# Mixed token shares per core, one shared inner band matrix, and a new order of the first products, in an 8-core pooling + MLP layer

## The diff under test

Every core now takes 256 tokens of the first sequence and 64 of the second, so that its tiles 0 and 1 lie inside one sequence and its tile 2 holds 32 tokens of the first and 64 of the second. Every core and tile shares one inner band matrix (the same in all cores); 32 columns per core and window (8 at each end of the two shares) come as small edge bands. The band of tile 2 is put together on GpSimd by four copies. The loads of the bands of tiles 1 and 2 are gone, the gains load after the pooling weights 0 and 1, and pooling weight 3 loads before the turned tokens. Tile 0's band is scaled in three instructions on two engines; tile 2's squares are summed on ScalarE alone. The low part of pooling weight 1 moves from GpSimd to VectorE. TensorE does the pooling products of all four windows and then the MLP quarters. Eleven warm-up products stand where there were thirteen.

```diff
-WARM_UP = 13
+WARM_UP = 11
@@ loads
             load_rows(0)
-            load_band(0)
-            sp.dma_start(gain[:, :, :], gains).then_inc(gain_in, 16)
+            sp.dma_start(inner[:, :, :], inner_band).then_inc(inner_in, 16)
+            sp.dma_start(edges[:, :, :], edge_bands).then_inc(edges_in, 16)
             load_rows(1)
             load_rows(2)
-            load_band(1)
-            load_band(2)
             load_pool_w(0)
             load_pool_w(1)
+            sp.dma_start(gain[:, :, :], gains).then_inc(gain_in, 16)
             load_pool_w(2)
             load_w(0)
+            load_pool_w(3)
             load_turned(0)
-            load_pool_w(3)
             load_turned(1)
@@ scalar
-            nc.scalar.activation(band_x[:, 0, :, :], band[:, 0, :, :], ACT.Copy,
-                                 scale=rs_x[:, 0:1]).then_inc(band_scaled[0], 1)
+            nc.scalar.activation(band_x[:, 0, 0:2, EDGE:], inner[:, 0:2, EDGE:], ACT.Copy,
+                                 scale=rs_x[:, 0:1]).then_inc(first_scaled_act, 1)
...
-            nc.scalar.activation(junk[:, HALF:D + 1], x_rows[:, LAST_TILE, HALF:D + 1], ACT.Square, scale=D ** -0.5,
+            nc.scalar.activation(junk[:, :], x_rows[:, LAST_TILE, :], ACT.Square, scale=D ** -0.5,
                                  accum_out=ms_x[:, LAST_TILE:TILES]).then_inc(ms_x_done[LAST_TILE], 1)
...
             split_pooled(1)
+            split_w(0)
             split_pooled(2)
-            split_w(0)
+            split_pool_w(3)
             split_pooled(3)
             split_h2(0)
-            split_pool_w(3)
             split_w(1)
@@ vector
+            nc.vector.tensor_scalar(band_x[:, 0, :, 0:EDGE], edges[:, :, 0:EDGE], rs_x[:, 0:1], None,
+                                    ALU.mult).then_inc(first_scaled_dve, 1)
+            nc.vector.tensor_scalar(band_x[:, 0, 2:4, EDGE:], inner[:, 2:4, EDGE:], rs_x[:, 0:1], None,
+                                    ALU.mult).then_inc(first_scaled_dve, 1)
             dve.wait_ge(x_in[1], 16)
             nc.vector.scalar_tensor_tensor(junk_dve[:, :], x_rows[:, 1, :], 1.0 / D, x_rows[:, 1, :], ALU.mult,
                                            ALU.mult, accum_out=ms_x[:, 1:2]).then_inc(ms_x_done[1], 1)
-            dve.wait_ge(x_in[LAST_TILE], 16)
-            dve.wait_ge(ms_x_done[1], 1)
-            nc.vector.scalar_tensor_tensor(junk_dve[:, 0:HALF], x_rows[:, LAST_TILE, 0:HALF], 1.0 / D,
-                                           x_rows[:, LAST_TILE, 0:HALF], ALU.mult, ALU.mult,
-                                           accum_out=ms_x[:, TILES:TILES + 1]).then_inc(ms_x_done[LAST_TILE], 1)
             scale_band(1)
             scale_band(2)
             split_pool_w(0)
+            split_pool_w(1)
@@ gpsimd
+            root(0)
+            pool.wait_ge(inner_in, 16)
+            pool.wait_ge(edges_in, 16)
+            nc.gpsimd.tensor_copy(last_band[:, :, 0:END - EDGE],
+                                  inner[:, :, 0:END - EDGE]).then_inc(last_band_made, 1)
...
+            root(1)
+            root(2)
...
-            split_pool_w(1)
             split_pool_w(2)
+            split_pool_w(3)
             split_w(0)
-            split_pool_w(3)
             split_w(1)
@@ tensor
-            pool_out(0)
-            pool_out(1)
-            pool_out(2)
-
-            for u, w in ((0, 0), (None, 3), (0, 1), (1, 0), (1, 1), (0, 2), (1, 2), (0, 3), (1, 3)):
-                if u is None:
-                    pool_out(w)
-                    continue
+            for w in range(WINDOWS):
+                pool_out(w)
+
+            for u, w in ((0, 0), (1, 0), (0, 1), (1, 1), (0, 2), (1, 2), (0, 3), (1, 3)):
                 pe.wait_ge(h2_lo_done, CT * (w + 1))
                 pe.wait_ge(*w_ready(u))
                 part(u, range(w * CT, (w + 1) * CT))
```

More of the change, by code:

```diff
@@ L32 @@
 FT = F // P
+PARTS = tuple(n // CORES for n in SEQS)
 OUT = P - 2 * HALO
-OUT_AT = list(range(0, T, OUT))
-OUT_N = [min(OUT, T - at) for at in OUT_AT]
+OUT_AT = [0, OUT, 2 * OUT]
+OUT_N = [OUT, OUT, T - 2 * OUT]
 TILES = len(OUT_AT)
 LAST_TILE = TILES - 1
+END = PARTS[0] - 2 * OUT
+assert END + 2 * HALO + PARTS[1] + 2 * HALO == P
+EDGE = 8
+EDGES = 4
 TOK_AT = [min(at, T - P) for at in range(0, T, P)]
@@ L60, with build @@
 PIECES = ((0, 1), (1, 2), (2, 4), (4, 6), (6, 7), (7, 8))
-WARM_UP = 13
+WARM_UP = 11
 TAIL_CLOCK = 5
-def build(nc, x_tiles, x_turned, bands, gains, pool_w, weights, ident_in, out):
+def build(nc, x_tiles, x_turned, inner_band, edge_bands, gains, pool_w, weights, ident_in, out):
     f32 = mybir.dt.float32
@@ L81, in room @@
                 return rooms.enter_context(nc.sbuf_tensor(name, shape, dt))
-            band = room("band", [P, TILES, WINDOWS, OUT])
+            inner = room("inner", [P, WINDOWS, OUT])
+            edges = room("edges", [P, WINDOWS, EDGES * EDGE])
+            last_band = room("last_band", [P, WINDOWS, T - 2 * OUT])
             band_x = room("band_x", [P, TILES, WINDOWS, OUT])
@@ L121, in build @@
         warm = sb("warm", [P, 1])
-        ms_x = sb("ms_x", [P, TILES + 1])
-        me_last = sb("me_last", [P, 1])
+        ms_x = sb("ms_x", [P, TILES])
         rs_x = sb("rs_x", [P, TILES])
@@ L149, in build @@
         x_in = [sem(f"x_in{i}") for i in range(TILES)]
-        band_in = [sem(f"band_in{i}") for i in range(TILES)]
+        inner_in = sem("inner_in")
+        edges_in = sem("edges_in")
         pw_in = [sem(f"pw_in{w}") for w in range(WINDOWS)]
@@ L156, in build @@
         ms_x_done = [sem(f"ms_x_done{i}") for i in range(TILES)]
-        me_last_done = sem("me_last_done")
+        last_band_made = sem("last_band_made")
         rs_x_done = sem("rs_x_done")
+        first_scaled_act = sem("first_scaled_act")
+        first_scaled_dve = sem("first_scaled_dve")
         band_scaled = [sem(f"band_scaled{i}") for i in range(TILES)]
@@ L215, in load_rows @@
                 sp.dma_start(x_rows[:, i, 0:D], x_tiles[i]).then_inc(x_in[i], 16)
-            def load_band(i):
-                sp.dma_start(band[:, i, :, :], bands[i]).then_inc(band_in[i], 16)
             load_rows(0)
-            load_band(0)
-            sp.dma_start(gain[:, :, :], gains).then_inc(gain_in, 16)
+            sp.dma_start(inner[:, :, :], inner_band).then_inc(inner_in, 16)
+            sp.dma_start(edges[:, :, :], edge_bands).then_inc(edges_in, 16)
             load_rows(1)
             load_rows(2)
-            load_band(1)
-            load_band(2)
             load_pool_w(0)
             load_pool_w(1)
+            sp.dma_start(gain[:, :, :], gains).then_inc(gain_in, 16)
             load_pool_w(2)
             load_w(0)
+            load_pool_w(3)
             load_turned(0)
-            load_pool_w(3)
             load_turned(1)
@@ L304, in _ @@
                                  accum_out=ms_x[:, 0:1]).then_inc(ms_x_done[0], 1)
-            act.wait_ge(band_in[0], 16)
+            act.wait_ge(inner_in, 16)
             act.wait_ge(rs_x_done, 1)
-            nc.scalar.activation(band_x[:, 0, :, :], band[:, 0, :, :], ACT.Copy,
-                                 scale=rs_x[:, 0:1]).then_inc(band_scaled[0], 1)
+            nc.scalar.activation(band_x[:, 0, 0:2, EDGE:], inner[:, 0:2, EDGE:], ACT.Copy,
+                                 scale=rs_x[:, 0:1]).then_inc(first_scaled_act, 1)
             act.wait_ge(x_in[LAST_TILE], 16)
             act.wait_ge(ms_x_done[0], 1)
-            nc.scalar.activation(junk[:, HALF:D + 1], x_rows[:, LAST_TILE, HALF:D + 1], ACT.Square, scale=D ** -0.5,
+            nc.scalar.activation(junk[:, :], x_rows[:, LAST_TILE, :], ACT.Square, scale=D ** -0.5,
                                  accum_out=ms_x[:, LAST_TILE:TILES]).then_inc(ms_x_done[LAST_TILE], 1)
@@ L355, in scale_band @@
             def scale_band(i):
-                dve.wait_ge(band_in[i], 16)
+                if i < LAST_TILE:
+                    unscaled = inner[:, :, :]
+                else:
+                    dve.wait_ge(last_band_made, 4)
+                    unscaled = last_band[:, :, :]
                 dve.wait_ge(rs_x_done, i + 1)
-                nc.vector.tensor_scalar(band_x[:, i, :, :], band[:, i, :, :], rs_x[:, i:i + 1], None,
+                nc.vector.tensor_scalar(band_x[:, i, :, 0:OUT_N[i]], unscaled, rs_x[:, i:i + 1], None,
                                         ALU.mult).then_inc(band_scaled[i], 1)
@@ L418, in _ @@
             dve.wait_ge(const_set, CONSTS)
+            dve.wait_ge(inner_in, 16)
+            dve.wait_ge(edges_in, 16)
+            dve.wait_ge(rs_x_done, 1)
+            nc.vector.tensor_scalar(band_x[:, 0, :, 0:EDGE], edges[:, :, 0:EDGE], rs_x[:, 0:1], None,
+                                    ALU.mult).then_inc(first_scaled_dve, 1)
+            nc.vector.tensor_scalar(band_x[:, 0, 2:4, EDGE:], inner[:, 2:4, EDGE:], rs_x[:, 0:1], None,
+                                    ALU.mult).then_inc(first_scaled_dve, 1)
             dve.wait_ge(x_in[1], 16)
@@ L478, in _, with root @@
```

(67 more changed lines are left out.)

## The program it belongs to

```python
def rms_norm(x, g):
    y = x * lax.rsqrt(jnp.mean(x * x, axis=-1, keepdims=True) + EPS)
    return y * g

def pool_mixer(h, w, scale):            # windows (2, 4, 8, 16), 256 channels each
    for g, win in enumerate(POOL_WINDOWS):
        lo = jnp.maximum(t - win // 2, 0)
        hi = jnp.minimum(t + win // 2, S)
        mean = (cs[hi] - cs[lo]) / (hi - lo)       # cs: running sum over tokens
        outs.append(mean - h[:, :, sl])
    return jnp.einsum('bsgc,gce->bsge', d, w).reshape(B, S, D) * scale

x = x + pool_mixer(rms_norm(x, norm_mix_g), pool_w, pool_scale)
h = rms_norm(x, norm_mlp_g)
a = jax.nn.relu(h @ w_up)
x = x + (a * a) @ w_down
return rms_norm(x, final_norm_g)
```

## Where the time went without the edit

| what | value |
|---|---|
| two timed runs | 265.75 and 282.73 us |
| profiled execution | 266.07 us, its span 264.2 us (core 5) |
| spans of the cores 0 to 7 | 263.7, 262.6, 263.3, 262.3, 264.1, 264.2, 262.2, 262.7 us |
| granted TensorE clock of the cores 0 to 7 | 0.989, 0.995, 0.990, 0.996, 0.989, 0.981, 0.996, 0.985 |
| TensorE busy | 251.8 us (95%) |
| VectorE, ScalarE, GpSimd busy | 127.3, 129.2, 12.1 us |
| banding products (L557) | 8.9 us busy, 4.0 us idle before them |
| DMA | 39.82 MB, mean 151 GB/s |

### One profiled run, no edit

How to read it: one execution, slowest core, us unless ns; L and a number is a source line. 1 busy time by engine, 2 the same in 40 slices (tenths; PEclk the granted TensorE clock), 3 DMA queues, 4 the chain that set the end, 5 groups by cost and what they waited for, 6 DMA issues and landing times.

```text
span 264.2 us, 4051 instructions; the slowest of 8 cores (262.2 to 264.2 us)
## 1 busy us (share of the span) xinstructions
PE 251.8 (95%) x1698; PEld 250.4 (95%) x1698; DVE 127.3 (48%) x162; ACT 129.2 (49%) x203; POOL 12.1 (5%) x14
## 2 busy tenths in 40 slices
PE   7499999999999999999999999999999999999990
PEld 7498999999999999999999999999999999999990
DVE  0359877657444455554444353443535353534014
ACT  4177599657766666677666223343434233432000
POOL 1238000000000000000000000000000000000010
PEclk9859999999999999999999999999999999999997
DMA  6999467554555455455554444555553545200005
GB/s 183 293 321 338 136 170 227 180 156 146 159 160 153 139 131 148 150 158 160 156 147 141 140 148 151 156 155 161 130 174 107 161 151 161 79 0 2 0 0 198
DMA packets 12657, 39.82 MB, mean 151 GB/s; under 512 B 1504, under 2 KB 3040, under 8 KB 12640
## 3 DMA queue, kind: packets, MB, share of 16 engines
q1 hardware_dynamic: 12640, 39.57, 50.0%
HBM read 38.26 MB, written 1.31 MB: 150 GB/s over the span
## 4 chain that ended last, share of the span: by engine, by line
PE 90%; DMA 3%; DVE 3%; issue 1%; SPq 1%; ACT 0%; DVEq 0%
PE ps L525 28%; PE ps L527 28%; PE ps L526 28%; DMA x_rows<-x_tiles 3%; PE ps L557 3%; DVE h_lo L379 1%; PE ps L550 1%; DVE y L470 1%; PE ps L601 0%; DVE x L373 0%; PE ps L610 0%; DVE dt_lo L365 0%; SPq L215 0%; PE ps L542 0%; PE ps L544 0%
## 5 line engine op out<-in xcount | busy, mean ns | idle before, releaser
L347 DVE TENSOR_TENSOR w_lo<-w_raw,w_hi 128x1024 fp32r<-128x1024 f32 x62 | 75.7, 1224 | 97.4 <-ACT w_hi L254 97.4
L254 ACT CAST w_hi<-w_raw 128x1024 fp32r<-128x1024 f32 x64 | 66.9, 1048 | 81.1 <-PE ps L527 81.1
L525 PE MATMUL ps<-h_hi,w_hi 128*128 128x320 f32 x256 | 79.5, 311 | 0.7 <-DVE h_lo L379 0.7
L526 PE MATMUL ps<-h_lo,w_hi 128*128 128x320 f32 x256 | 79.1, 309 | 0.0
L527 PE MATMUL ps<-h_hi,w_lo 128*128 128x320 f32 x256 | 79.1, 309 | 0.0
L525 PE MATMUL ps<-a_hi,w_hi 128*128 128x320 f32 x256 | 78.8, 308 | 0.0
L526 PE MATMUL ps<-a_lo,w_hi 128*128 128x320 f32 x256 | 78.8, 308 | 0.0
L527 PE MATMUL ps<-a_hi,w_lo 128*128 128x320 f32 x256 | 78.8, 308 | 0.0
L525 PEld LDWEIGHTS ps<-h_hi,w_hi 128*128 128x128 f32 x256 | 48.0, 188 | 1.3 <-DVE h_lo L379 1.3
L526 PEld LDWEIGHTS ps<-h_lo,w_hi 128*128 128x128 f32 x256 | 48.1, 188 | 0.1
L527 PEld LDWEIGHTS ps<-h_hi,w_lo 128*128 128x128 f32 x256 | 48.0, 188 | 0.0
(11 more groups left out here) (59 smaller groups left out, 115.6 us busy)
## 6 DMA issues: line engine op xcount, KB each, us to landing
w_raw<-weights SPq DMA_DIRECT2D x64, 512.0 KB, 4.2
x_rows<-x_tiles SPq DMA_DIRECT2D x3, 512.0 KB, 7.3
xt<-x_turned SPq DMA_DIRECT2D x4, 320.0 KB, 11.9
pw_raw<-pool_w SPq DMA_DIRECT2D x4, 256.0 KB, 9.0
band<-bands SPq DMA_DIRECT2D x3, 224.0 KB, 8.4
out<-y SPq DMA_DIRECT2D x4, 160.0 KB, 2.5
out<-y SPq DMA_DIRECT2D x2, 320.0 KB, 2.9
ident<-ident_in SPq DMA_DIRECT2D x1, 64.0 KB, 14.1
```

The source lines that it names most:

```text
L254: nc.scalar.copy(w_hi[:, u % SPLIT, :, :], w_raw[:, u % RAW, :, :]).then_inc(w_hi_done, 1)
L347: nc.vector.tensor_tensor(w_lo[:, u % SPLIT, :, :], w_raw[:, u % RAW, :, :], w_hi[:, u % SPLIT, :, :].bitcast(f32), ALU.subtract).then_inc ...
L525: nc.tensor.matmul(dst, hi, b_hi, start=(opens and j == 0), stop=False)
L526: nc.tensor.matmul(dst, hi, b_lo, start=False, stop=False)
```

## Measured

Run time went up by 0.52%.

The changed kernel takes 1.0052 times the time of the kernel before (95% interval 1.0029 to 1.0074): slower by about 1.4 us. Its undisturbed runs lie between 266.73 and 268.85 us, those of the kernel before between 265.75 and 266.66 us; a die at a lower clock lifts some runs of either kernel above 279 us, and such runs (and, in one experiment, such cores) are left out of every comparison here.

What follows compares the result with a forecast made beforehand. TensorE was taken to bound the kernel, row loads tile 1; only the first 34 us change. An earlier start (0.7 us) and half the clock's 2.0 us, reorder nothing, gave 264.4 us, 8 in 10 between 262.0 and 266.8 us.

Steps and rivals of the forecast that it cites:

- Within 2%: Whole kernel: time within 2% of the kernel before, chance 0.88; faster by over 2% 0.07, slower by over 2% 0.05.
- Earlier start of tile 1: First stretch, TensorE: tile 1 should start near 11.4 us, 0.7 us earlier.
- Half of the clock's 2 us given back: First stretch, tiles 1 and 2: about half of the 2.0 us tied to the half clock on core 5 is regained.
- a pause ahead of tile 1 of about 2.4 us: TensorE between tiles 0 and 1: pause shrinks from 2.94 us to about 2.4 us, keeping the full clock on some cores.
- Start and clock together: First stretch: 0.7 us from the start plus about half of the clock's 2.0 us, 1.7 us off 266.07 us.
- I give the reorder nothing net: Pooling products ahead of the MLP: filling a 0.6 us gap is offset by waiting for unit 1; net zero.
- The wait that the forecast had in mind: TensorE at MLP unit 1: waits for its 2.64 us low part, now later in GpSimd's queue; no separate size given.
- The adverse case of the forecast: GpSimd's copies and longer queue hold unit 1 back by 2 us, slowest core keeps half clock: 267.5 us; no separate chance.
- A second loss of the clock in the new wait: TensorE's wait for unit 1: the clock falls again there, bringing 271.5 us; slower by over 2% had chance 0.05.

## Review

### Why the prediction was wrong

The forecast was 264.4 us, 1.7 us less than the kernel before; measured is a ratio of 1.0052 (1.0029 to 1.0074), about 1.4 us more, and the undisturbed runs, but for one, lie above 266.8 us, where the range ended. "Within 2%" was right, the direction was not. The main cause: the new order on GpSimd and ScalarE puts GpSimd's two 2.5 us subtractions (the low parts of MLP units 0 and 1) back to back over VectorE's first low-part pair of h. Both engines' instructions read two operands from SBUF, and the pair takes 4.77 us where it takes 1.01 us with GpSimd idle, so TensorE, with all pooling products already done, waits up to 2.67 us. With the subtractions replaced by a write-only memset at the same place, the pair took 1.01 us and the kernel 0.9933 times the time before (0.9892 to 0.9974). GpSimd was also done 2.6 us sooner in that run, so its gain is not the hold's alone; of the 4 us by which the slowest core of the changed kernel came late to MLP unit 2, the hold is about 2.4 us, an estimate from that core's rows.

- **Earlier start of tile 1: right.** The forecast had 0.7 us, from the gain load moved away and half of tile 2's squares taken off VectorE. TensorE starts on tile 1 at 11.48 us on the slowest core after, for 12.14 us on the slowest before.
- **Half of the clock's 2 us given back: the size was met on the slowest core, by luck; the reason was wrong, but it did not decide.** On the slowest cores the 32 products of tiles 1 and 2 took 5.75 us for 6.86 us, 1.1 us less, though the clock was lost there too: already in tile 0 (2.79 us for 2.04 us), and it was back sooner (0.91 from 15 to 18 us, for 0.50 before). The forecast had put the gain down to a pause ahead of tile 1 of about 2.4 us (its own numbers, 11.4 less 9.21 us, give 2.2 us). The pause did shrink (2.94 us on the slowest core before, 0.99 us on the slowest after, 0.2 to 2.2 us on all eight), yet every core after lost the clock for a part of the first 21 us (0.50 to 0.68 in its lowest window of 3 us), where three of eight had kept 1.00 before. Four cores lost it already in tile 0, behind a pause of 1.9 to 2.4 us between a warm-up that is two products shorter and tile 0. With the two products put back five cores kept the clock to 21 us, and the kernel still took 266.73 and 269.35 us.
- **Start and clock together.** On the slowest cores the pooling products start at 17.08 us for 18.79: 1.7 us earlier, the very sum that was forecast; in the median of the cores only 0.3 us earlier. The gain was there on the slowest core, in part by luck, and was then spent.
- **"I give the reorder nothing net": the step that failed.** From the first pooling product to MLP unit 2 it takes 18.1 us for 16.4 in the median, and 18.1 for 15.4 on the slowest cores, 2.7 us more. A wait of 2.67 us stands there where it was 0.57 us, and the chain of VectorE and ScalarE that makes h, 2.11 us a window behind it, keeps TensorE, which needs 1.76 us, from making it up. With the orders on ScalarE, GpSimd and TensorE alone put back it was 16.4 us again and the one run that counts took 265.28 us.
- **Where the wait was seen.** The forecast did look at GpSimd's queue, but expected TensorE to wait for its product, the low part of unit 1. What TensorE waited for was VectorE, held by GpSimd's reads: on the slowest core the low part of unit 1 was there at 26.62 us, the held pair at 26.96 us. The wait that the forecast had in mind was thus not absent but covered; without the hold it would have been some 1.4 us (the same estimate). The adverse case of the forecast (267.5 us, by a longer GpSimd queue) came close in time, with another wait ending last. A second loss of the clock in the new wait, put at 4 us more, did occur on three cores (0.60 to 0.82 from 24 to 27 us), but they took 18.0 to 18.6 us from the first pooling product to unit 2, where two cores with the full wait of 2.67 us and no such loss took 18.1 us, and with unit 2 at 33.3 to 34.4 us none of them was the latest.

The trace before had the sign: pairs of h_lo of 2.61 and 1.98 us beside pairs of 1.01 us of the same shape, the long ones exactly where GpSimd was busy. The forecast does not mention VectorE's low parts of h; it looked at GpSimd's instructions for their own length alone. The page "SBUF — State Buffer" of the Trainium skill, section "Who interferes with whom", states that a VectorE instruction with two SBUF inputs contends with a GpSimd instruction that reads SBUF, not with one that only writes it. The same page of the Trainium skill, section "Summary: rules for kernel authors", says that of two such instructions the second one to issue blocks until the first finishes. This case agrees: the pair took 4.77 us beside two subtractions, the first of which had started 0.53 us ahead of it, and 1.01 us beside a memset. A pair with one operand in PSUM took 1.00 us beside a subtraction.

TensorE's new order is not at fault: with the memsets in place of the subtractions it ran from the first pooling product to unit 2 in 14.1 to 14.5 us, with no pause ahead of the MLP, and with TensorE's old order alone put back the wait grew to 4.3 to 4.4 us on the four cores that count.

### What to carry to other kernels

When work is moved to, or reordered on, GpSimd, look at which VectorE instructions with two SBUF operands will run beside it, and price each at one whole GpSimd instruction, not at its own length; the same group showing 1.0 us here and 2.6 us there in the trace before is the warning. An order that takes from TensorE the work with which it filled a wait pays only if the chain behind that wait is short. And a gain ahead of such a hold can be lost behind it: with two more warm-up products the pooling products began 1.5 us earlier in the median, MLP unit 2 only 0.3 us.

### What the runs showed of the hardware

The held pair of the changed kernel on core 2, its first instruction in the timeline and both in the view of the source line (ns, shortest, median, longest):

```profile
22.19 2.23 DVE L390 SCALAR_TENSOR_TENSOR h_lo<-x,gain,h_hi 128x320 fp32r<-128x320 f32 x1
...
L390 DVE SCALAR_TENSOR_TENSOR h_lo<-x,gain,h_hi x2: 2226/2424/2622, 22.2 to 24.3; 128x320 fp32r<-128x320 f32 x2
```

- The hold goes instruction by instruction. In the pair of 4.77 us the two instructions took 2.23 and 2.62 us (0.55 us each with GpSimd idle); GpSimd's two subtractions, about 2.5 us each (half of 4.96 us), end at about 24.1 and at 26.62 us, and the pair's instructions about 0.3 us behind each: one GpSimd instruction held one VectorE instruction, and the second subtraction, too, ended ahead of the pair's second instruction. GpSimd paid little: its two took 4.96 us together, one that ran beside other work 2.42 us.
- A GpSimd memset of 128x1024 took 0.95 us and left a VectorE pair that began during it at 1.01 us.
- The length of a pause alone did not tell whether the clock falls: before, core 1 kept 1.00 over a pause of 2.42 us and core 7 lost it over one of 2.31 us.
